# Hybrid Mamba-2 / GLA decoder layer on eight cores: the norm's reciprocal root kept in its PSUM bank, all of xn written by VectorE, and the a_log step placed behind a norm

## The chip, the cores and the metric

The kernel runs on the eight NeuronCores of one Trainium2 chip, each with its own eighth of the tokens and no exchange between cores. The metric is the device time in microseconds of the slowest core. Engines are called PE (TensorE matmul), PEld (its weight load), DVE (VectorE), ACT (ScalarE), POOL (GpSimd) and SP (SyncE), as the profile calls them.

## The reference, cut to what matters

```python
D_MODEL, SEQ, D_FF, EPS = 1024, 2048, 2816, 1e-6
def _rms(x, w):
    xf = x.astype(jnp.float32)
    out = xf * lax.rsqrt(jnp.mean(xf * xf, axis=-1, keepdims=True) + EPS) * w.astype(jnp.float32)
    return out.astype(x.dtype)

def _swiglu(x, w_up, w_down):
    gate, up = jnp.split(x @ w_up, 2, axis=-1)
    return (jax.nn.silu(gate) * up) @ w_down

def _layer(x, ...):
    x = x + 0.5 * _swiglu(_rms(x, g_ffn1), w_ffn1_in, w_ffn1_out)
    mix, new_state = _mixer(_rms(x, g_mix), ...)      # h @ w_in, conv, SSD and GLA scans, @ w_out
    x = x + mix
    x = x + 0.5 * _swiglu(_rms(x, g_ffn2), w_ffn2_in, w_ffn2_out)
    return x, new_state

# after the one layer: y = _rms(x, g_final); inside _mixer: a = -jnp.exp(a_log)
```

There are four norms over the model width: before the first FFN, before the mixer, before the second FFN, and at the end. The change is about how they are evaluated.

## The kernel before, in words

**Tokens and tiles.** A core holds 2176 tokens, in 17 chunks of 128, as `xT` (1024 features = 8 blocks of 128 partitions, tokens in the free dimension, f32). Two halves h are worked one after the other: h = 0 has tiles ti of 512 and 512 tokens, h = 1 has tiles of 384, 384 and 384 (the last one is split in two of 192 at the very end). `X` (`b_xn`) holds the normed activations in bf16, `gT` the FFN's hidden products.

**Units.** `make_order()` writes the whole program as one list of units by hand; each engine walks that list and does its share of each unit. The order is thus the program order on every engine. The dense units are:

- `NS`, `N1`, `N2`: one norm of one tile. `NS` (ACT) squares the 8 blocks of `xT`. `N1` sums them over the partitions by 8 matmuls against a matrix of ones into one PSUM bank (PE), and ACT takes Ln and then Exp with scale -0.5 of it, which gives the reciprocal root in the SBUF tile `rstd` (`b_rstd`). `N2` with kc = 0 to 7 writes block kc of `X` as xT * g * rstd, a SCALAR_TENSOR_TENSOR on DVE. `pooled()` names the blocks (2, 5, 7, or 2, 5) of some tiles that POOL makes instead: for those ACT first writes xT * g to a buffer (`b_buf<-b_x,b_pv`), and POOL multiplies it by `rstd`. The first index of a norm is j: 0 is the first FFN's, 1 the mixer's, 2 the second FFN's. No tile of j = 0 is pooled; the others make 28 blocks of 120 on POOL.
- `YS`, `Y1`, `Y2`: the same for the final norm, with its own table `pooled_end()`.
- `FA`, `FU`, `FB`: gate, up and down products of an FFN. FA and FU are 8 matmuls each, FB is 5 or 6; DVE reads each result from its PSUM bank (for FA after a Tanh on ACT), and an FB result is added into `xT`.
- `GD`, `GK`, `TM` (v, z, g), `QK`, `XB`: the projections of the mixer; `WO` its output product.
- `AX`: ACT takes Exp of `a_log` in place, DVE casts the identity matrix and multiplies the result by -1.

**Interleaving.** `tile_by_tile` and `ahead` put the norm of the tile before among the products of the next tile: NS, two FB (or WO) units, then N1 and the eight N2 woven into the six units that are left. From "FOUR" to "EIGHT", `merge` also weaves in the recurrence (units R, seg, xs, y, att, om, mix and others: the chunk-by-chunk SSD and GLA scans), which PE, DVE, ACT and POOL all share.

**PSUM banks.** There are eight banks, `Dk[0]` to `Dk[7]` (`pd`). `psum()` in `Plan` hands them out to the dense units in turn; before PE writes a bank it waits until the last user's reader is done (`bank_free`). From FOUR to EIGHT the recurrence holds banks 4 to 7, and the dense units turn over banks 0 to 3 alone. An `N1` holds its bank until ACT's Ln has read it: `psum(i, ("ac", c["ac"] + 1))`. Since `rstd` is one tile, Ln of a norm waits until every reader of the norm before is done with it (`i["rstd"]`).

**Lines.** 934: every matmul but a few. 1198: every ACTIVATE. 1455 and 1452: SCALAR_TENSOR_TENSOR and TENSOR_TENSOR of DVE. 1461: DVE with one scalar. 1717: POOL's TENSOR_TENSOR. 1727: POOL's weight loads (`b_ring<-wst`).

## Time and profile before

| what | value |
|---|---|
| time, median of 3 executions | 1432.27 us (1428.62 to 1566.02) |
| the profiled execution | 1428.85 us, span of its slowest core (core 1) 1427.3 us |
| spans of the eight cores in it | 1418.6 to 1427.3 us, mean granted TensorE clock 0.984 to 0.989 |
| PEld, ACT, POOL busy | 721.6 us, 539.1 us, 383.3 us |
| DMA | 173.60 MB at a mean of 122 GB/s |
| POOL, xn blocks | 28 instructions, 34.2 us |
| ACT table loads | 25, of 1283 ns |

The page puts 79% of the chain that ended last on PE and 7% on DVE. In the forty slices of the span PE is at eight tenths or more from the second to the last but one. The chip's clock for TensorE is granted at one of two levels, 2.4 GHz (1.00) and 1.2 GHz (0.50); the row PEclk shows 9 nearly everywhere, so the half level comes only in short stretches. Times in a timeline are in microseconds from the start of the span.

### The profile page before, as it was taken

How to read it: one execution, taken by the hardware profiler on the slowest of the kernel's cores; microseconds unless marked ns; L12 is line 12 of the kernel's file. 1: busy time of each engine (PE TensorE's matmuls, PEld its weight loads, DVE VectorE, ACT ScalarE, POOL GpSimd, SP SyncE). 2: the span in 40 equal slices, each digit the busy share in tenths (PEclk: the TensorE clock that was granted, in tenths of full speed). 3: DMA queues.
4: the chain of work that ended last, by engine and by line, in shares of the span. 5: the costliest groups of instructions: out<-in, count | busy, mean ns of one | idle time of the engine just before them, and what ended most of it. 6: DMA issues, size and time to landing. Idle time of an engine off the chain costs nothing.

```text
span 1427.3 us, 25319 instructions; the slowest of 8 cores (1418.6 to 1427.3 us)
## 1 busy us (share of the span) xinstructions
PE 1357.3 (95%) x7789; PEld 721.6 (51%) x7789; DVE 861.6 (60%) x1613; ACT 539.1 (38%) x1263; POOL 383.3 (27%) x512
## 2 busy tenths in 40 slices
PE   4999999899989999999889998999999999999996
PEld 1344444344456566665445444444454565665664
DVE  1444454456678766776855656767677554454656
ACT  2301001567643234335667654243333432203025
POOL 0010010110334454443610434545444220000002
PEclk9999999899999999999999999999999999999998
DMA  8863543375688866563456863766663433634523
GB/s 192 214 101 61 82 65 64 66 155 135 171 196 229 205 121 123 127 131 90 93 150 154 189 144 59 172 127 123 149 136 65 78 69 55 115 65 88 113 58 133
DMA packets 107953, 173.60 MB, mean 122 GB/s; under 512 B 26392, under 2 KB 63280, under 8 KB 107824
## 3 DMA queue, kind: packets, MB, share of 16 engines
q0 software_dynamic: 26784, 86.16, 37.0%
q1 hardware_dynamic: 81040, 85.84, 19.6%
q8 instruction: 67, 1.10, 0.3%
q14 instruction: 62, 0.51, 0.1%
HBM read 219.95 MB, written 38.16 MB: 181 GB/s over the span
## 4 chain that ended last, share of the span: by engine, by line
PE 79%; DVE 7%; issue 4%; ACT 4%; DMA 4%; POOL 1%; SPq 1%; DVEq 0%; ACTq 0%; POOLq 0%
PE pd L934 78%; DMA b_x<-xT 2%; DVE b_xn L1455 2%; ACT b_buf L1198 1%; DVE b_buf L1455 1%; DMA b_ST<-st_ssd 1%; ACT L1198 1%; DVE b_x L1455 1%; DMA zg_t<-b_buf 1%; DVE b_gT L1452 0%; DVE b_xdt L1452 0%; ACT b_rstd L1198 0%; PE pd L1145 0%; SPq L1984 0%; DVE b_gT L1455 0%
## 5 line engine op out<-in xcount | busy, mean ns | idle before, releaser
L934 PE MATMUL pd<-b_xn,b_ring 128*128 128x384 bf16 (+2 forms) x4040 | 779.3, 351 | 22.8 <-DVE b_xn L1455 15.7
L934 PEld LDWEIGHTS pd<-b_xn,b_ring 128*128 128x128 bf16 (+1 forms) x4040 | 393.5, 98 | 378.9 <-issue 49.9
L934 PE MATMUL pd<-b_gT,b_ring 128*128 128x384 bf16 (+2 forms) x1800 | 336.9, 346 | 1.4 <-DVE b_x L1455 0.7
L1198 ACT ACTIVATE b_buf<-pd 128x384 f32<-128x384 f32 (+1 forms) x268 | 143.3, 538 | 492.1 <-PE pd L934 457.6
L1455 DVE SCALAR_TENSOR_TENSOR b_buf<-b_buf,pd 128x384 f32<-128x384 f32 (+1 forms) x220 | 133.5, 607 | 286.1 <-ACT b_buf L1198 285.9
L1727 POOL DMA_DIRECT2D b_ring<-wst x186 | 104.3, 561 | 678.9 <-PE pd L934 637.4
L934 PEld LDWEIGHTS pd<-b_gT,b_ring 128*128 128x128 bf16 x1800 | 174.4, 99 | 148.9 <-issue 6.1
L1455 DVE SCALAR_TENSOR_TENSOR b_x<-pd,b_x 128x384 f32<-128x384 f32 (+2 forms) x328 | 190.6, 596 | 73.5 <-PE pd L934 72.3
L1452 DVE TENSOR_TENSOR b_gT<-b_buf,pd 128x384 bf16<-128x384 f32 (+1 forms) x220 | 133.4, 606 | 38.0 <-PE pd L934 29.7
L1455 DVE SCALAR_TENSOR_TENSOR b_xn<-b_x,b_pv,b_rstd 128x384 bf16<-128x384 f32 (+1 forms) x92 | 82.8, 930 | 27.4 <-ACT b_rstd L1198 26.0
L934 PE MATMUL pd<-b_ring,b_xn 128*128 128x512 bf16 x408 | 96.7, 386 | 0.5 <-DVE b_x L1455 0.5
L1198 ACT ACTIVATE b_xn<-b_x 128x512 bf16<-128x512 f32 (+1 forms) x96 | 51.1, 570 | 52.9 <-DVE b_x L1452 21.7
L934 PEld LDWEIGHTS pd<-b_ring,b_xn 128*128 128x128 bf16 x408 | 39.6, 99 | 50.9 <-issue 8.7
L934 PE MATMUL pd<-b_mixed,b_ring 128*128 128x384 bf16 (+1 forms) x320 | 59.6, 347 | 0.0
L1455 DVE SCALAR_TENSOR_TENSOR b_buf<-b_gT,b_pv,b_buf 128x384 f32<-128x384 f32 (+2 forms) x72 | 42.4, 615 | 25.9 <-ACT b_buf L1198 22.3
L1455 DVE SCALAR_TENSOR_TENSOR b_gT<-b_gT,b_pv 128x384 f32<-128x384 f32 (+2 forms) x72 | 43.2, 625 | 21.6 <-ACT b_gT L1198 20.9
L1198 ACT ACT_TABLE_LOAD x25 | 32.1, 1283 | 49.5 <-PE pd L934 39.3
L1717 POOL TENSOR_TENSOR b_xn<-b_buf,b_rstd 128x384 bf16<-128x384 f32 (+1 forms) x28 | 34.2, 1237 | 58.4 <-ACT b_buf L1198 58.3
L934 PEld LDWEIGHTS pd<-b_mixed,b_ring 128*128 128x128 bf16 x320 | 31.3, 98 | 27.4
L1389 ACT CAST b_STb<-b_ST 128x512 bf16<-128x512 f32 x16 | 9.9, 618 | 89.4 <-DVE b_ST L1452 89.4
L934 PE MATMUL pd<-b_xn,b_onesb 128*128 128x512 bf16 (+1 forms) x96 | 23.8, 373 | 18.7 <-ACT b_xn L1198 17.0
L1198 ACT ACTIVATE b_dec<-b_bca,b_nac 128x128 bf16<-128x128 f32 x136 | 41.5, 391 | 0.0
(159 smaller groups left out, 1075.6 us busy)
## 6 DMA issues: line engine op xcount, KB each, us to landing
b_ring<-wst POOLq DMA_DIRECT2D x120, 512.0 KB, 6.8
b_ring<-wst POOLq DMA_DIRECT2D x32, 384.0 KB, 6.1
b_ring<-wst POOLq DMA_DIRECT2D x32, 320.0 KB, 5.0
b_bca<-acum_t SPq DMA_DIRECT2D x17, 512.0 KB, 8.3
zg_t<-b_buf SPq DMA_DIRECT2D x28, 256.0 KB, 4.1
b_qkb<-qkb_t SPq DMA_DIRECT2D x17, 384.0 KB, 6.1
b_x<-xT SPq DMA_DIRECT2D x3, 1536.0 KB, 17.4
b_xc<-xc_t SPq DMA_DIRECT2D x17, 256.0 KB, 4.7
```

Of the source, the lines that this page charges most:

```text
L934: return e.matmul(out, lhsT=lhsT, rhs=rhs, start=start, stop=stop)
L1198: return e.activation(out=out, in_=in_, func=func, **kw)
L1389: e.copy(out=STb, in_=ST).then_inc(sem["STb"], 1)
L1452: return e.tensor_tensor(out=out, in0=a, in1=b, op=op)
L1455: return e.scalar_tensor_tensor(out=out, in0=a, scalar=s, in1=b, op0=op0, op1=op1)
L1717: return e.tensor_tensor(out=out, in0=a, in1=b, op=op)
L1727: e.dma_start(out=slotv(s)[:, 0:cols], in_=wst_d[src, :, 0:cols]).then_inc(sem["w%d" % P.place[s]], 16)
```

## The change

1. `pooled()` returns nothing for any tile: DVE makes all 120 blocks of xn, ACT's 28 scaled copies and POOL's 28 products go. `pooled_end()` stays.
2. Ln and Exp of N1 and Y1 write their result into the PSUM bank that holds the sums, and N2 and Y2 on DVE read it there. The SBUF tile `rstd` is written only for the final norm's tiles that POOL shares in, by one more Exp ahead of the one in place; only those wait for the tile's last readers.
3. The bank of a norm is kept from N1 until its last N2 (Y2) is done, and `psum()` passes over kept banks. So one bank fewer turns meanwhile: seven of eight, or three of four. N1 of (2, 0, 0) takes one of the banks 0 to 3.
4. `AX` stands behind the last N2 of (1, 0, 0), not behind its N1.

```diff
 def pooled(j, h, ti):
-    if (j, h) == (0, 0):
-        return (), ()
-    if (j, h, ti) in ((2, 0, 1), (2, 1, 2)):
-        return (2, 5, 7), (0, 1, 2, 3)
-    if (j, h, ti) in ((1, 0, 1), (1, 1, 2)):
-        return (2, 5), (4, 5)
-    if (j, h) == (0, 1):
-        return (), ()
-    return (2, 5, 7), (4, 5, 6, 7)
+    return (), ()
...
-    o.insert(o.index(("N1", 1, 0, 0)) + 1, ("AX",))
+    o.insert(o.index(("N2", 1, 0, 0, 7)) + 1, ("AX",))
...
-        def psum(i, until):
+        kept = []
+
+        def psum(i, until, among=range(8)):
 
             nonlocal turn_b
+            while banks[turn_b % len(banks)] in kept or banks[turn_b % len(banks)] not in among:
+                turn_b += 1
             b = banks[turn_b % len(banks)]
...
+        def factors(i, s, by, kc):
+
+            i["rs"], i["bank"] = s["rs"][by], s["bank"]
+            if by == "dv":
+                s["read"] = c["dv"]
+            if kc == 7:
+                held[s["bank"]] = ("dv", s["read"])
+                kept.remove(s["bank"])
...
-                psum(i, ("ac", c["ac"] + 1))
+                assert not kept
+                psum(i, None, range(4) if u == ("N1", 2, 0, 0) else range(8))
+                kept.append(i["bank"])
...
                 def rsqrt(i, h, ti, gcol):
                     n = xtile(h, ti)[1]
+                    b = Dk[i["bank"]][:, 0:n]
                     at.wait_ge("pe", i["pe"] + 1)
-                    for by, upto in i["rstd"].items():
-                        at.wait_ge(by, upto)
                     at.wait_ge("init", 1)
-                    act(rstd[:, 0:n], Dk[i["bank"]][:, 0:n], AF.Ln, bias=epst, scale=1.0 / D).then_inc(sem["ac"], 1)
+                    act(b, b, AF.Ln, bias=epst, scale=1.0 / D).then_inc(sem["ac"], 1)
                     at.wait_ge("ac", i["ac"] + 1)
-                    act(rstd[:, 0:n], rstd[:, 0:n], AF.Exp, scale=-0.5).then_inc(sem["ac"], 1)
+                    if i["pooled"]:
+                        for by, upto in i["rstd"].items():
+                            at.wait_ge(by, upto)
+                        act(rstd[:, 0:n], b, AF.Exp, scale=-0.5).then_inc(sem["ac"], 1)
+                    act(b, b, AF.Exp, scale=-0.5).then_inc(sem["ac"], 1)
...
-                    stt(X[:, kc, xsl], xT[:, kc, gsl], pv[:, g:g + 1], rstd[:, 0:n], ALU.mult, ALU.mult).then_inc(sem["dv"], 1)
+                    stt(X[:, kc, xsl], xT[:, kc, gsl], pv[:, g:g + 1], Dk[i["bank"]][:, 0:n], ALU.mult, ALU.mult).then_inc(sem["dv"], 1)
```

**Place 1, DVE, the norm (1, 0, 0) among the last FB units of the first FFN.** `b_x<-pd,b_x` is an FB's reader, `b_xn<-b_x,b_pv,b_rstd` an N2, and the CAST with the TENSOR_SCALAR on `b_pv` is AX. Before:

```order
L1455 SCALAR_TENSOR_TENSOR b_x<-pd,b_x 128x512 x10
L1555 CAST b_identb<-b_cst 128x128
L1461 TENSOR_SCALAR b_pv<-b_pv 128x8
L1455 SCALAR_TENSOR_TENSOR b_x<-pd,b_x 128x512
L1455 SCALAR_TENSOR_TENSOR b_xn<-b_x,b_pv,b_rstd 128x512
L1455 SCALAR_TENSOR_TENSOR b_x<-pd,b_x 128x512
```

The same place in the changed kernel:

```order
L1468 SCALAR_TENSOR_TENSOR b_xn<-b_x,b_pv,pd 128x512
L1468 SCALAR_TENSOR_TENSOR b_x<-pd,b_x 128x512
L1468 SCALAR_TENSOR_TENSOR b_xn<-b_x,b_pv,pd 128x512 x2
L1468 SCALAR_TENSOR_TENSOR b_x<-pd,b_x 128x512
L1468 SCALAR_TENSOR_TENSOR b_xn<-b_x,b_pv,pd 128x512
L1468 SCALAR_TENSOR_TENSOR b_x<-pd,b_x 128x512
L1468 SCALAR_TENSOR_TENSOR b_xn<-b_x,b_pv,pd 128x512
L1468 SCALAR_TENSOR_TENSOR b_x<-pd,b_x 128x512
L1468 SCALAR_TENSOR_TENSOR b_xn<-b_x,b_pv,pd 128x512 x2
L1568 CAST b_identb<-b_cst 128x128
L1474 TENSOR_SCALAR b_pv<-b_pv 128x8
```

AX's two rows moved from ahead of the first N2, and of the FB reader before it, to behind the eighth; and DVE has the blocks 2, 5 and 7 of this tile, too.

**Place 2, PE, the norm (1, 1, 0) among FB units of the second half (four banks turn).** Numbers are those of the PSUM banks. The row with `b_onesb` is N1; the rows `x5` are FB units 2 to 7 of tile 1, then units 0 and 1 of tile 2; the last row is N1 of (1, 1, 1). Before:

```order
L934 MATMUL pd3<-b_xn,b_onesb 128x384 x8
L934 MATMUL pd0<-b_gT,b_ring 128x384 x5
L934 MATMUL pd1<-b_gT,b_ring 128x384 x5
L934 MATMUL pd2<-b_gT,b_ring 128x384 x5
L934 MATMUL pd3<-b_gT,b_ring 128x384 x5
L934 MATMUL pd0<-b_gT,b_ring 128x384 x5
L934 MATMUL pd1<-b_gT,b_ring 128x384 x5
L934 MATMUL pd2<-b_gT,b_ring 128x384 x5
L934 MATMUL pd3<-b_gT,b_ring 128x384 x5
L934 MATMUL pd0<-b_xn,b_onesb 128x384 x8
```

In the changed kernel:

```order
L944 MATMUL pd0<-b_xn,b_onesb 128x384 x8
L944 MATMUL pd1<-b_gT,b_ring 128x384 x5
L944 MATMUL pd2<-b_gT,b_ring 128x384 x5
L944 MATMUL pd3<-b_gT,b_ring 128x384 x5
L944 MATMUL pd1<-b_gT,b_ring 128x384 x5
L944 MATMUL pd2<-b_gT,b_ring 128x384 x5
L944 MATMUL pd3<-b_gT,b_ring 128x384 x5
L944 MATMUL pd0<-b_gT,b_ring 128x384 x5
L944 MATMUL pd1<-b_gT,b_ring 128x384 x5
L944 MATMUL pd2<-b_xn,b_onesb 128x384 x8
```

The norm's bank was written again by the fourth FB unit behind N1 and waited for Ln; now units 5, 6 and 7 turn over three banks, and unit 0 of the next tile is the first to write the norm's bank, behind its eighth N2. At the next norm (bank 2) it is GD, seven units behind N1, that writes the bank again.

**Place 3, PE, the norm (1, 1, 2) among the mixer's projections of h = 1.** The first row is its N1, then GK twice (`b_wgk2s`), a v unit and QK. Before:

```order
L934 MATMUL pd2<-b_xn,b_onesb 128x384 x8
L934 MATMUL pd3<-b_gT,b_wgk2s 128x384
L934 MATMUL pd0<-b_gT,b_wgk2s 128x384
L934 MATMUL pd1<-b_ring,b_xn 128x512 x8
L934 MATMUL pd2<-b_xn,b_ring 128x384 x8
```

In the changed kernel:

```order
L944 MATMUL pd1<-b_xn,b_onesb 128x384 x8
L944 MATMUL pd2<-b_gT,b_wgk2s 128x384
L944 MATMUL pd3<-b_gT,b_wgk2s 128x384
L944 MATMUL pd0<-b_ring,b_xn 128x512 x8
L944 MATMUL pd1<-b_xn,b_ring 128x384 x8
```

QK, four units behind N1, writes the norm's bank in both; before, that bank was free once Ln had read it, now once the eighth N2 is done.

## Rows read from the trace of the kernel before

**Rows 1.** The page, busy time, share of the span and instructions by engine
```profile
PE 1357.3 (95%) x7789; PEld 721.6 (51%) x7789; DVE 861.6 (60%) x1613; ACT 539.1 (38%) x1263; POOL 383.3 (27%) x512
```
**Rows 2.** Waits: who waited for whom, us in total, times, longest us
```profile
PE pd L934 <- DVE b_xn L1455: 15.7, 22, 2.6
```
**Rows 3.** Tile b_x on DVE: duration ns min/median/max, first and last start
```profile
L1455 DVE SCALAR_TENSOR_TENSOR b_x<-pd,b_x x328: 342/558/693, 79.8 to 1416.0; 128x384 f32<-128x384 f32 x92, 128x512 f32<-128x512 f32 x64, 128x192 f32<-128x192 f32 x8
L1455 DVE SCALAR_TENSOR_TENSOR b_xn<-b_x,b_pv,b_rstd x92: 602/746/3780, 20.1 to 1156.9; 128x384 bf16<-128x384 f32 x55, 128x512 bf16<-128x512 f32 x37
```
**Rows 4.** Groups by line and form: busy us, mean ns | idle before, releasers
```profile
L1455 DVE SCALAR_TENSOR_TENSOR b_x<-pd,b_x 128x384 f32<-128x384 f32 x184 | 98.6, 554 | 33.9 <-PE pd L934 33.2
L1455 DVE SCALAR_TENSOR_TENSOR b_xn<-b_x,b_pv,b_rstd 128x384 bf16<-128x384 f32 x55 | 45.6, 857 | 8.3 <-ACT b_rstd L1198 6.9 <-PE pd L934 1.4
L1455 DVE SCALAR_TENSOR_TENSOR b_xn<-b_x,b_pv,b_rstd 128x512 bf16<-128x512 f32 x37 | 37.3, 1039 | 19.1 <-ACT b_rstd L1198 19.1
L1717 POOL TENSOR_TENSOR b_xn<-b_buf,b_rstd 128x384 bf16<-128x384 f32 x17 | 20.0, 1189 | 35.5 <-ACT b_buf L1198 35.4
```
**Rows 5.** Timelines of ACT, DVE, PE: start, length, what [idle before]; norm (1, 0, 0)
```profile
262.31 0.63 ACT L1198 ACTIVATE b_rstd<-b_rstd 128x512 f32<-128x512 f32 x1
...
264.98 0.17 DVE L1461 TENSOR_SCALAR b_pv<-b_pv 128x8 f32<-128x8 f32 x1 [5.62 <-ACT b_pv L1198]
...
265.70 2.95 DVE L1455 SCALAR_TENSOR_TENSOR b_xn<-b_x,b_pv,b_rstd 128x512 bf16<-128x512 f32 x1
268.57 0.68 DVE L1455 SCALAR_TENSOR_TENSOR b_x<-pd,b_x 128x512 f32<-128x512 f32 x1
269.17 0.74 DVE L1455 SCALAR_TENSOR_TENSOR b_xn<-b_x,b_pv,b_rstd 128x512 bf16<-128x512 f32 x1
...
268.79 0.38 PE L934 MATMUL pd<-b_xn,b_ring 128*40 128x512 bf16 x1 [2.16 <-DVE b_xn L1455]
...
274.43 1.01 PE L934 MATMUL pd<-b_xn,b_ring 128*40 128x512 bf16 x2 [0.84 <-DVE b_xn L1455]
```
**Rows 6.** Windows: us; busy of PE, PEld, DVE, ACT, POOL; granted clock, DMA share, GB/s
```profile
269.54:279.78 10.24, 7.96 (x18) 2.39 (x19) 4.74 (x8) 4.08 (x7) 0.00 (x0) 0.50 0.29 52
...
842.98:846.39 3.41, 3.37 (x9) 1.25 (x10) 0.23 (x1) 2.22 (x4) 0.00 (x0) 0.50 0.47 91
863.46:866.87 3.41, 3.33 (x17) 1.67 (x18) 3.37 (x6) 0.00 (x0) 0.00 (x0) 0.50 0.20 46
```
**Rows 7.** Timelines of DVE, PE, ACT and PE: norms (2, 0, 0) and (2, 0, 1)
```profile
835.97 3.78 DVE L1455 SCALAR_TENSOR_TENSOR b_xn<-b_x,b_pv,b_rstd 128x512 bf16<-128x512 f32 x1
...
843.02 7.42 PE L934 MATMUL pd<-b_xn,b_ring 128*128 128x512 bf16 x26 [1.26 <-DVE b_xn L1455]
...
855.41 1.93 ACT L1198 ACTIVATE b_buf<-b_x,b_pv 128x512 f32<-128x512 f32 x3
...
863.54 0.59 PE L934 MATMUL pd<-b_xdt,b_dec 128*128 128x64 bf16 x8 [4.02 <-DVE b_xdt L1452]
```
**Rows 8.** Timelines of PE, DVE and ACT: norms (1, 1, 0) to (1, 1, 2)
```profile
680.50 1.97 PE L934 MATMUL pd<-b_gT,b_ring 128*128 128x384 bf16 x10 [0.44 <-DVE b_x L1455]
...
683.65 0.61 DVE L1455 SCALAR_TENSOR_TENSOR b_xn<-b_x,b_pv,b_rstd 128x384 bf16<-128x384 f32 x1
...
686.17 0.58 ACT L1198 ACTIVATE b_rstd<-pd,b_epst 128x384 f32<-128x384 f32 x1 [1.82 <-POOL b_xn L1717]
...
692.05 1.46 PE L934 MATMUL pd<-b_xn,b_ring 128*40 128x384 bf16 x8 [1.35 <-DVE b_x L1455]
...
697.91 1.46 PE L934 MATMUL pd<-b_xn,b_onesb 128*128 128x384 bf16 x8
...
702.53 4.17 PE L934 MATMUL pd<-b_xn,b_ring 128*128 128x384 bf16 x24
...
709.33 0.39 PE L934 MATMUL pd<-b_xdt,b_dec 128*128 128x64 bf16 x8 [0.79 <-DVE b_xdt L1452]
```
**Rows 9.** Timeline of ACT: table load ahead of Ln of the norm (0, 1, 2)
```profile
397.59 1.28 ACT L1198 ACT_TABLE_LOAD   x1 [3.98 <-DVE b_xn L1455]
```

More of the change, by code:

```diff
@@ L549, in __init__ @@
                 self.recs_from[u[1]] = [held[b] for b in (4, 5, 6, 7)]
+                assert not [b for b in kept if b > 3]
             elif k == "EIGHT":
@@ L564, in __init__ @@
                 i["sq"] = self.at[("NS" if k == "N1" else "YS",) + u[1:]]["ac"]
-                psum(i, ("ac", c["ac"] + 1))
+                assert not kept
+                psum(i, None, range(4) if u == ("N1", 2, 0, 0) else range(8))
+                kept.append(i["bank"])
                 c["pe"] += 1
-                c["ac"] += 2
                 i["pooled"] = {}
                 kcs, bufs = pooled(*u[1:]) if k == "N1" else pooled_end(*u[1:])
+                c["ac"] += 3 if kcs else 2
+                i["rs"] = {"dv": c["ac"], "gx": i["ac"] + 2}
                 for n, kc in enumerate(kcs):
@@ L577, in __init__ @@
                 j, h, ti, kc = u[1:]
-                i["rs"] = self.at[("N1", j, h, ti)]["ac"] + 2
+                s = self.at[("N1", j, h, ti)]
                 i["sq"] = self.at[("N1", j, h, ti)]["pe"] + 1
@@ L583, in __init__ @@
                 c[by] += 1
+                factors(i, s, by, kc)
                 rread[by] = c[by]
@@ L587, in __init__ @@
                 h, ti, kc = u[1:]
-                i["rs"] = self.at[("Y1", h, ti)]["ac"] + 2
+                s = self.at[("Y1", h, ti)]
                 i["x"] = self.xready[(h, ti, kc)]
@@ L596, in __init__ @@
                 c[by] += 1
+                factors(i, s, by, kc)
                 rread[by] = c[by]
@@ L1486, in Y2 @@
                     at.wait_ge("ac", i["rs"])
-                    stt(o[:, 0:n], xT[:, kc, gsl], pv[:, PV_GF + kc:PV_GF + kc + 1], rstd[:, 0:n], ALU.mult, ALU.mult).then_inc(sem["dv"], 1)
+                    stt(o[:, 0:n], xT[:, kc, gsl], pv[:, PV_GF + kc:PV_GF + kc + 1], Dk[i["bank"]][:, 0:n], ALU.mult, ALU.mult).then_inc(sem["dv"], 1)
                 def FA(i, f, h, g, m, ti):
```

## The prediction, made before the changed kernel had run

> **What bounds the kernel now.** I read the page first: PE is busy for 1357.3 of the span's 1427.3 us [rows 1], so everything that any edit can give lies in the 70 us in which PE stands, in what its clock loses, and nowhere else. Next, the list of waits: PE waits 22 times for a block of xn that DVE writes, 15.7 us in all [rows 2]. Those are the waits that this change touches. The reader is to see that they are few, and that they cluster at the norms. Third, the view of one tile: the N2 instruction takes 602 ns at least and 3780 ns at most, while the FB reader, which has the same shape but takes one of its two inputs from PSUM, never takes more than 693 ns in 328 executions [rows 3]. By form that is a mean of 857 ns (384 columns) and 1039 ns (512) for N2, against 554 ns for the reader at 384 [rows 4]. An N2 is long just where a GpSimd instruction runs, and GpSimd's own xn block takes 1189 ns [rows 4].
>
> By the Trainium skill (SBUF — State Buffer, Who interferes with whom) a VectorE instruction with two SBUF inputs and a GpSimd instruction that reads SBUF exclude each other for their whole length, and a VectorE instruction with one SBUF input is not affected. The trace agrees: 3780 ns at most for the one kind, 693 ns for the other.
>
> **The price of the new N2.** With the factor in PSUM, N2 has the form of the FB reader: I take 0.55 us at 384 columns and 0.69 us at 512, each about 0.09 less when they follow one another (the reader at 268.57 starts 0.60 ahead of the next instruction [rows 5]), so 0.46 and 0.60. An undisturbed N2 of before comes to 0.53 and 0.66, so the form itself gives 0.07. All of them: 48 blocks of 512 and 72 of 384 make 48 x 0.69 + 72 x 0.55 = 73 us, against 83 us for the 92 of before (45.6 + 37.3, [rows 4]). DVE does 28 more blocks in 10 us less. The bounds: at best this; at worst the present means, where 28 more blocks cost DVE 28 x 0.95 = 27 us.
>
> The Trainium skill (VectorE: DVE Perf Modes, The TRN2 errata) states the opposite sign: 58 cycles of fixed cost for an SBUF source, 120 for a PSUM source. An estimate by that page: 65 ns more per block instead of 48 to 70 ns less; over the 48 blocks on which PE waits below that would take some 5 us from my result, 1424 in place of 1419. The trace has 554 ns for the reader from PSUM against 602 ns for the shortest N2, so the sum goes by the trace.
>
> The removed ACT copies, three of 1.93 us together [rows 7], matter only where something queues behind them on ACT. The two ACT steps now write PSUM; they read it at 0.58 today [rows 8] and I leave their price as it is (plus or minus 0.1).
>
> **The sum, place by place.** Positive is time saved.
>
> *Norm (1, 0, 0).* Exp is done at 262.94, but DVE stands 5.62 us for a_log's Exp, AX ends at 265.15, the first N2 then takes 2.95, and PE's last two matmuls of GD run at 274.43 to 275.44 [rows 5]. In the changed kernel the first N2 starts at about 263.0. Behind it stand eight N2 and five FB readers, 13 x 0.60 = 7.8, so the last block is there at 270.9 and GD ends at 271.2: 4.2 saved. These waits also cost clock: from 269.54 to 279.78 it is granted at 0.50 [rows 6], the half level after PE had stood for most of five us. At half rate 10.24 us of work that PE bounds cost about 5.1. PE will still be paced by N2 through GD, so I expect a third of the stretch to stay: 3.4 saved (0 to 5.1).
>
> *Norms (2, 0, 0) and (2, 0, 1).* The third N2 takes 3.78, a GpSimd block on either side, and PE starts FA's last two matmuls at 843.02 [rows 7]. Undisturbed, the last N2 follows WO's last reader by 1.2 and is there at 839.9: 3.3 saved. Next, PE stands 4.02 before the recurrence's y, for `b_xdt` [rows 7]: that instruction waits on DVE behind an FA reader and N2s, the FA reader behind a Tanh, the Tanh behind the three copies of 1.93. Without the copies and with N2s of 0.60 I get 2.7 less there. Each of the two waits is followed by 3.41 us at 0.50 [rows 6], 1.7 each; both should go: 3.4 (0 to 3.4). Together 9.4.
>
> *Norm (0, 1, 2).* Ln's table load stands 3.98 until DVE's last N2 of the norm before has read `rstd` [rows 9]; with a bank of its own that wait goes, some 2 us, and the N2s behind it are not disturbed. PE is short of work there only in part: 2 (0 to 4).
>
> *Elsewhere.* Two further norms with PE paced by eight N2: 8 x 0.07 each, 1.1. The end, where Y2 is cheaper by 0.07 over 14 blocks while tiles shared with GpSimd wait for one more Exp (0.4): 0.9 (0 to 3). AX behind the norm costs nothing: its results are used only by the recurrence, later.
>
> Gains: 7.6 + 9.4 + 2 + 2 = 21.
>
> *The cost: the kept bank.* Between FOUR and EIGHT only four banks turn, and the norm now keeps one until its eighth N2. At (1, 1, 0) unit 0 of the next tile writes that bank, and PE began it at 680.50. DVE's last N2 of before ended at 683.65 + 0.61 = 684.26 [rows 8]; with three more blocks (1.38) and about 0.8 less for price and disturbance it ends at 684.9. So PE stands from 680.7 to 685.0. Two FB units (0.81 each) and N1 bring the sums to 688.1. Ln of before started at 686.17, after 1.82 of waiting for GpSimd [rows 8]; it now starts at 688.2, the first N2 at 689.5. Eight N2, five readers and two others (0.86) take 13 x 0.46 + 0.86 = 6.9: 696.4. GD, which writes this norm's bank, started at 692.05: 4.4 late. The third N1, at 697.91 before, comes at 702.2; its N2s start at 704.9, eight of them and two GK readers take 4.7, and QK starts at 709.7 against 702.53. That is 7.2 late, of which the present wait of 0.79 at 709.33 is taken back [rows 8]: 6.5 (2 to 7.2). Three new waits of 3 to 4.3 us; the present one of 4.02 was followed by one half-rate stretch of 3.41 [rows 6], so I add two of those, 3.4 (0 to 8). At (2, 1, 0) and (2, 1, 1) eight banks turn: PE gets back to the kept bank after seven units of 1.3 (a third of 4.17, [rows 8]) = 9.1, and the norm takes 2.8 + 14 x 0.46 = 9.2 with the readers between: 0.5 each, 1. Cost: 10.9.
>
> **Sum.** 21 - 10.9 = 10 saved. The profiled execution took 1428.85, so 1419. The median of the runs shown is 1432.27, its lowest 1428.62; the profiled one stands at the low end, and half the change is 0.7% either way.
>
> **The rivals.**
>
> *The kept bank takes everything (not faster, or slower): 0.17.* The mechanism is that of 680 to 710 alone. For it speaks that every link there is serial. Against it: one wait of 4.02 cost only 3.41 us of half rate. Its price: 7.2 of standing, three stretches of 6.8 at half rate (10), 1.5 in the second FFN: 19; with the clock gains of 268 and 842 at their low end (gains 14) the time is 1434. It decides from the point at which PE loses over 21 us in all there. The Trainium skill (TensorE: Matmul & The Clock Gate, A second HAM failure mode: psum-queue depth-cycling) names short idle times of PE between groups, while PSUM banks are cycled, as a cause of lost clock; no row of the kernel before shows such a stretch with four banks.
>
> *The waits at the kept bank are covered: 0.15.* PE already waits in that stretch (0.44, 1.35, 0.79, [rows 8]) and DVE is quicker afterwards. Then 3 in place of 10.9 is lost: 1411.
>
> *N2 is not cheaper from PSUM: 0.08.* If GpSimd's other instructions still hold it, or PSUM is dearer, 28 blocks more on DVE cost it up to 27 us, a third of it on PE's path: the gains halve, the cost rises by 5: about 1434. Against it stands the maximum of 693 [rows 3].
>
> **How the numbers follow.** The forecast, 1414 to 1425, has 0.60; the covered bank (1407 to 1413) 0.15, the kept bank that takes all (1427 to 1438) 0.17, the dear N2 0.08. The range is 1408 to 1431: it leaves out the ends of the two costly cases and the far end of the covered one. 2% is about what a measurement of this kernel can tell from no change, 29 us. No case reaches that: the highest gains I can put together (9.3 + 9.4 + 4 + 4 = 27, no cost) fall short of it, and a loss of 29 needs the costs of two rivals. So faster 0.03, same 0.94, slower 0.03.
>
> **What would show it.** In the changed kernel's profile: N2 with `pd` as source at 554 and 690 ns, at most 0.7; no half-rate stretch of 10 us at 269; FA's wait at 843 and y's wait at 863 down to about 1; GD's end 4 us earlier. On the other side, PE waits of 3 to 4 us for DVE's `b_xn` before an FB unit near 670, before GD and before QK, with half-rate stretches behind them. If those waits are absent, or N2 has maxima above one us, the step is wrong.

## The result, and the profile after

| | before | changed |
|---|---|---|
| median (6 runs each) | 1431.08 us | 1438.97 us (1438.0 to 1442.73) |
| ratio | 1 | 1.0068 (95%: 1.0056 to 1.0080) |
| profiled execution / span of its slowest core | 1428.85 / 1427.3 us (core 1) | 1438.56 / 1437.0 us (core 5) |

By the ratio the kernel got 9.7 us slower. By the bound of 2% that is the same, but the forecast was 1419 with a range up to 1431, so it missed on the slow side by 20 us.

The page of the changed kernel, busy time by engine, answers to [rows 1]:

```profile
PE 1360.7 (95%) x7789; PEld 722.3 (50%) x7789; DVE 851.4 (59%) x1641; ACT 523.5 (36%) x1238; POOL 342.8 (24%) x484
```

DVE executes 28 instructions more in 10 us less, as foreseen, and ACT and POOL have less to do. PE does the same matmuls. So the loss is not more work; it must lie in where PE stands and in the clock behind it. PE's waits by what ended them (us in total, times, longest), against [rows 2]:

```profile
PE pd L944 <- DVE b_xn L1468: 24.9, 25, 4.5
PE pd L944 <- ACT b_xn L1208: 15.0, 4, 7.2
PE pd L944 <- DVE b_buf L1468: 6.6, 5, 4.1
```

The waits for DVE's `b_xn` have grown from 15.7 to 24.9 us though an xn block is made sooner than before, and there is a new one of 4.1 us for `b_buf`, the final norm's output. The four waits for ACT's `b_xn` are old ones (17.0 us before).

The view of one tile, N2 in all its executions (ns least/median/most), and the groups by form (busy us, mean ns), against [rows 3, 4]:

```profile
L1468 DVE SCALAR_TENSOR_TENSOR b_xn<-b_x,b_pv,pd x120: 602/611/751, 19.7 to 1163.1; 128x384 bf16<-128x384 f32 x72, 128x512 bf16<-128x512 f32 x48
...
L1468 DVE SCALAR_TENSOR_TENSOR b_xn<-b_x,b_pv,pd 128x384 bf16<-128x384 f32 x72 | 41.0, 608 | 6.9 <-ACT pd L1208 3.6 <-PE pd L944 3.2
L1468 DVE SCALAR_TENSOR_TENSOR b_xn<-b_x,b_pv,pd 128x512 bf16<-128x512 f32 x48 | 33.7, 743 | 19.5 <-ACT pd L1208 18.6 <-ACT b_pv L1208 0.9
```

N2 is never longer than 751 ns; but it is 608 and 743 ns, not 554 and 690.

Timeline of PE on the slowest core: the norm (1, 0, 0), then the four-bank stretch (first an FB unit in the middle, then FB unit 0 of the next tile, GD, QK), then the norms (2, 0, 0) and (2, 0, 1), then (2, 1, 0) and (2, 1, 1), then the end. Columns are start, length, what, and in brackets the idle time before it and what ended it:

```profile
266.51 0.38 PE L944 MATMUL pd<-b_xn,b_ring 128*40 128x512 bf16 x1 [0.70 <-DVE b_xn L1468]
267.77 0.38 PE L944 MATMUL pd<-b_xn,b_ring 128*40 128x512 bf16 x1 [0.88 <-DVE b_xn L1468]
269.02 0.38 PE L944 MATMUL pd<-b_xn,b_ring 128*40 128x512 bf16 x1 [0.88 <-DVE b_xn L1468]
...
672.65 1.96 PE L944 MATMUL pd<-b_gT,b_ring 128*128 128x384 bf16 x10 [1.27 <-DVE b_x L1468]
679.10 3.36 PE L944 MATMUL pd<-b_gT,b_ring 128*128 128x384 bf16 x10 [4.49 <-DVE b_xn L1468]
693.28 2.50 PE L944 MATMUL pd<-b_xn,b_ring 128*40 128x384 bf16 x8 [3.72 <-DVE b_xn L1468]
708.49 6.83 PE L944 MATMUL pd<-b_xn,b_ring 128*128 128x384 bf16 x24 [3.49 <-DVE b_xn L1468]
...
847.49 0.38 PE L944 MATMUL pd<-b_xn,b_ring 128*128 128x512 bf16 x1 [0.30 <-DVE b_xn L1468]
848.15 5.56 PE L944 MATMUL pd<-b_xn,b_ring 128*128 128x512 bf16 x25 [0.28 <-DVE b_xn L1468]
...
863.95 0.39 PE L944 MATMUL pd<-b_xdt,b_dec 128*128 128x64 bf16 x8 [0.63 <-DVE b_xdt L1465]
...
870.04 0.38 PE L944 MATMUL pd<-b_qz,b_kt 128*128 128x128 bf16 x4 [1.33 <-DVE b_t L1465]
871.95 1.44 PE L944 MATMUL pd<-b_xn,b_ring 128*128 128x512 bf16 x3 [1.53 <-DVE b_xn L1468]
...
1139.06 1.46 PE L944 MATMUL pd<-b_mixed,b_ring 128*128 128x384 bf16 x8 [0.56 <-DVE b_xn L1468]
1151.48 0.81 PE L944 MATMUL pd<-b_xn,b_ring 128*128 128x384 bf16 x4 [0.56 <-DVE b_xn L1468]
...
1411.78 0.96 PE L944 MATMUL pd<-b_gT,b_ring 128*128 128x192 bf16 x5 [4.08 <-DVE b_buf L1468]
```

At 269 PE waits less than a microsecond each time, where it waited 2.16 [rows 5]. The three waits at the kept bank are there, 4.49, 3.72 and 3.49. The y's wait of 4.02 [rows 7] has become 0.63, but six us later two new ones of 1.33 and 1.53 follow. And at 1411.78 an FB unit of the last tile stands 4.08 for a bank: it is the one that Y1 of tile 0 keeps until its eighth Y2.

Windows on the same core: us; busy of PE, PEld, DVE, ACT, POOL; granted clock, DMA share, GB/s; against [rows 6]:

```profile
269.00:273.70 4.70, 4.39 (x12) 1.60 (x13) 0.75 (x3) 0.86 (x2) 0.00 (x0) 0.64 0.87 128
676.47:683.30 6.83, 4.20 (x14) 1.99 (x15) 4.63 (x11) 1.05 (x2) 0.98 (x2) 0.50 0.00 0
693.54:696.95 3.41, 3.41 (x11) 1.22 (x9) 0.00 (x0) 1.51 (x4) 0.00 (x0) 0.50 0.20 40
707.19:714.02 6.83, 5.53 (x18) 2.36 (x19) 2.44 (x5) 0.65 (x2) 0.00 (x0) 0.50 0.27 71
672.00:716.00 44.00, 31.63 (x146) 15.13 (x147) 24.92 (x52) 17.06 (x40) 9.83 (x12) 0.81 0.34 72
871.03:877.86 6.83, 5.91 (x14) 2.10 (x15) 3.44 (x6) 2.37 (x8) 1.60 (x2) 0.50 0.11 40
```

The same 44 us of the kernel before:

```profile
672.00:716.00 44.00, 38.81 (x230) 19.88 (x228) 33.73 (x56) 31.23 (x78) 23.16 (x23) 1.00 0.40 85
```

PE stands 12.4 us of 44 where it stood 5.2, and 17.07 us go by at the half level (0.50) where there were none; on the other seven cores it is 13.7 or 17.1 us. In 13.1 of these 17.07 us PE was busy (4.20 + 3.41 + 5.53), work that takes half as long at the full level. The clock of 0.64 in the 4.70 us from 269.00 means that one stretch of 3.41 us at the half level is left there, of 10.24 before; four cores have one and four have none.

To see where a difference arises I subtracted, for the same matmul on the same core, its start in the kernel before from that in the changed one, and took the median over the cores whose matmul records are complete. Positive is late, in us; the heads are times in the kernel before. Here are all runs; their ratios are to the kernel before, with 95% intervals. Where the text below compares standing or busy time "over the same matmuls", it is taken in the same way.

| kernel | 290 | 660 | 712 | 740 | 820 | 890 | 1300 | end | ratio |
|---|---|---|---|---|---|---|---|---|---|
| changed | -6.5 | -6.1 | 7.4 | 7.7 | 7.7 | 4.6 | 4.9 | 8.5 | 1.0068 (1.0056 to 1.0080) |
| 1 no GpSimd xn | -4.1 | -2.6 | -1.3 | -0.7 | -0.7 | -2.0 | -2.3 | -2.1 | 0.9977 (0.9967 to 0.9987) |
| 2 factor in PSUM | -2.2 | -0.7 | 8.4 | 9.6 | 9.6 | 4.2 | 4.6 | 8.2 | 1.0037 (1.0024 to 1.0050) |
| 3 AX alone | -3.0 | -3.2 | -3.4 | -2.4 | -2.4 | -3.1 | -3.1 | -3.4 | 0.9983 (0.9972 to 0.9993) |
| 4 no PSUM factor | -5.1 | -0.9 | 0.4 | 1.4 | 1.4 | 0.5 | -0.6 | -0.6 | 0.9976 (0.9966 to 0.9985) |
| 5 as 4, bank held | -4.9 | -3.0 | 11.8 | 11.7 | 11.7 | 12.2 | 11.8 | 11.8 | 1.0077 (1.0065 to 1.0090) |
| 6 four-bank norms by SBUF | -5.5 | -4.3 | -3.0 | 1.8 | 1.8 | -3.1 | -2.8 | 0.9 | 0.9996 (0.9986 to 1.0006) |
| 7 final norm by SBUF | -5.2 | -7.3 | 6.2 | 6.5 | 6.5 | 3.9 | 4.6 | 4.8 | 1.0091 (1.0052 to 1.0129) |
| 8 both by SBUF | -4.2 | -1.1 | 0.3 | 5.1 | 5.1 | 1.4 | 0.8 | 0.8 | 0.9964 (0.9952 to 0.9975) |
| 9 bank back late | -4.4 | -8.3 | -11.0 | -11.0 | -11.0 | -15.9 | -16.3 | -12.8 | 0.9927 (0.9915 to 0.9939) |
| 10 as 8, turn | -6.6 | -7.9 | -6.5 | -6.1 | -6.1 | -10.0 | -9.7 | -9.7 | 0.9943 (0.9928 to 0.9958) |
| 11 as 10, GpSimd | -6.4 | -6.8 | -6.0 | -5.5 | -5.5 | -11.1 | -9.2 | -9.5 | 0.9932 (0.9919 to 0.9944) |
| 12 as 9, final by SBUF | -4.9 | -2.0 | -4.5 | -4.1 | -4.1 | -8.2 | -8.0 | -7.8 | 0.9916 (0.9901 to 0.9930) |

Each row is one profiled execution, so its end may differ from the timed ratio by some us (row 12 was a long execution, row 9 lost less around 475 than most). What a step between two columns shows is firmer, and the ratios decide. The ratios leave out executions in which the cores of one die had a lower granted clock than the others (one of the six of the kernel before, so its median stands too high and the medians differ by 7.9 us only), which also hit the profiled execution of run 2, so that its row is the median of two cores on the other die. Two long executions (1450.54 and 1456.02 us) that stayed in make the interval of run 7 wide.

The changed row reads: 6.5 gained by 290, 13.5 lost between 660 and 712, 3.1 gained between 820 and 890, 3.6 lost at the end.

### The profile page after: what moved, and what is told of

It is laid out like the page before. It is cut to its first block, busy times and chain, and to the rows that moved or that the text cites. A ratio compares the mean times of both kernels' runs of the same rounds, so it can differ in the third digit from the quotient of the medians.

```text
span 1437.0 us, 25174 instructions; the slowest of 8 cores (1426.6 to 1437.0 us)
## 1 busy us (share of the span) xinstructions
PE 1360.7 (95%) x7789; PEld 722.3 (50%) x7789; DVE 851.4 (59%) x1641; ACT 523.5 (36%) x1238; POOL 342.8 (24%) x484
## 4 chain that ended last, share of the span: by engine, by line
PE 78%; DVE 7%; issue 4%; DMA 4%; ACT 3%; POOL 1%; SPq 1%; DVEq 0%; ACTq 0%; POOLq 0%
PE pd L944 78%; DMA b_x<-xT 2%; DVE b_xn L1468 2%; DVE b_buf L1468 1%; ACT b_buf L1208 1%; DMA b_qkb<-qkb_t 1%; DMA b_SG<-st_gla 1%; DVE b_x L1468 1%; DMA zg_t<-b_buf 1%; ACT L1208 0%; DVE b_gT L1465 0%; DVE b_xdt L1465 0%; PE pd L1155 0%; ACT b_dec L1208 0%; DVE b_mtok L1468 0%
## 5 line engine op out<-in xcount | busy, mean ns | idle before, releaser
L944 PE MATMUL pd<-b_gT,b_ring 128*128 128x384 bf16 (+2 forms) x1800 | 338.0, 346 | 11.7 <-DVE b_buf L1468 5.9
L1468 DVE SCALAR_TENSOR_TENSOR b_xn<-b_x,b_pv,pd 128x384 bf16<-128x384 f32 (+1 forms) x120 | 74.8, 662 | 26.4 <-ACT pd L1208 22.2
L1465 DVE TENSOR_TENSOR b_x<-pd,b_x 128x384 f32<-128x384 f32 (+1 forms) x40 | 24.3, 610 | 25.0 <-PE pd L944 25.0
```

The costliest lines, as they stand in the source:

```text
L944: return e.matmul(out, lhsT=lhsT, rhs=rhs, start=start, stop=stop)
L1465: return e.tensor_tensor(out=out, in0=a, in1=b, op=op)
L1468: return e.scalar_tensor_tensor(out=out, in0=a, scalar=s, in1=b, op0=op0, op1=op1)
```

## The experiments

**1 and 2: the two parts alone.** Run 1 keeps `pooled()` empty and has the factor in SBUF; run 2 has the old table and the factor in the kept bank. AX stands in its old place in both. The switch, used in all that follows, is a function `form`, "sb" for the old way and "ps" for the new:

```diff
-                psum(i, None, range(4) if u == ("N1", 2, 0, 0) else range(8))
-                kept.append(i["bank"])
+                if i["form"] == "sb":
+                    psum(i, ("ac", c["ac"] + 1))
+                else:
+                    psum(i, None, range(4) if u == ("N1", 2, 0, 0) else range(8))
+                    kept.append(i["bank"])
```

> Part 1 of the change alone: DVE writes all 120 blocks of xn, the factor stays in SBUF, no bank is kept, AX stands where it stood. Theory A (the kept bank is what costs): 1424 us, ratio to before 0.995 (0.992 to 0.998). PE waits before FB, GD and QK between 678 and 712 us are under 1.5 us each, no stretch of more than 3.41 us at the half clock there; the gains at 835 to 870 us are kept, since no GpSimd xn runs beside N2; that at 269 us is about half (N2 no longer takes 2.95, but AX is still ahead). Theory B (the 28 more blocks on DVE are what costs, wherever the factor lies): 1437 us, ratio 1.004, with waits of 2 to 4 us for xn between 678 and 712 us.

> Part 2 alone: the factor in its PSUM bank, which is kept until the last N2; GpSimd makes its 28 blocks as before (from a second Exp into SBUF), AX stands where it stood. Theory A (the kept bank costs by its being kept): 1437 us, ratio 1.004 (1.001 to 1.007): waits of 2 to 4 us for DVE between 678 and 712 us and at 1410 us stay, though three blocks less stand on DVE. N2 takes 608 and 743 ns also beside GpSimd's blocks. Theory B (what makes the wait long is DVE's three more blocks): the waits halve, 1430 us, ratio 0.999.

Measured: 1428.59 us (0.9977) and 1436.21 us (1.0037). Theory B falls for both: with all 28 blocks more on DVE, run 1 loses 1.3 us between 660 and 712; with none of them, run 2 loses 9.1 there. The waits of run 2 at the same three places (PE, timeline of core 1):

```profile
679.87 3.36 PE L962 MATMUL pd<-b_gT,b_ring 128*128 128x384 bf16 x10 [2.92 <-DVE b_xn L1494]
693.94 1.46 PE L962 MATMUL pd<-b_xn,b_ring 128*40 128x384 bf16 x8 [2.75 <-DVE b_xn L1494]
706.93 5.52 PE L962 MATMUL pd<-b_xn,b_ring 128*128 128x384 bf16 x24 [2.91 <-DVE b_xn L1494]
```

Three blocks less on DVE shorten each wait by 0.6 to 1.6 us and leave the rest. Run 1 gained about 4 us less than theory A wanted; it lacks them in part between 820 and 890 (1.3 gained), of which more below. Before GD and QK it has no wait, but one of 2.07 us for an FB reader (`b_x`) at 687, more than theory A allowed. Its N2, with the factor in SBUF and no xn on GpSimd, and that of run 2 (core 1), from PSUM with GpSimd's blocks beside it:

```profile
L1486 DVE SCALAR_TENSOR_TENSOR b_xn<-b_x,b_pv,b_rstd x120: 601/618/3308, 20.5 to 1156.9; 128x384 bf16<-128x384 f32 x72, 128x512 bf16<-128x512 f32 x48
```

```profile
L1494 DVE SCALAR_TENSOR_TENSOR b_xn<-b_x,b_pv,pd x92: 604/612/752, 19.3 to 1156.3; 128x384 bf16<-128x384 f32 x55, 128x512 bf16<-128x512 f32 x37
```

The long one of run 1 lies beside a GpSimd product of the recurrence (timeline of DVE and POOL):

```profile
836.90 3.31 DVE L1486 SCALAR_TENSOR_TENSOR b_xn<-b_x,b_pv,b_rstd 128x512 bf16<-128x512 f32 x1
...
837.08 2.01 POOL L1748 TENSOR_TENSOR b_bca<-b_bca,b_cst 128x1024 f32<-128x1024 f32 x1
839.04 0.61 POOL L1748 TENSOR_TENSOR b_eqk<-b_qkb 128x256 f32<-128x256 f32 x1
```

So taking xn off GpSimd ends only a part of the disturbance, and reading the factor from PSUM ends all of it, even with GpSimd's xn blocks in place. By the Trainium skill (SBUF — State Buffer, Who interferes with whom) a VectorE instruction with two SBUF inputs contends with a GpSimd instruction that reads SBUF, and one with at most one SBUF input, outside the 2-port modes, does not; 3308 against 752 ns agrees.

**3 and 4: AX.** Run 3 is the kernel before with AX moved; run 4 is run 1 with AX moved.

```diff
-    o.insert(o.index(("N1", 1, 0, 0)) + 1, ("AX",))
+    o.insert(o.index(("N2", 1, 0, 0, 7)) + 1, ("AX",))
```

> The kernel before with AX moved behind the last N2 of the norm (1, 0, 0), nothing else. Theory A: the first N2 starts at 263 and not at 265.7 us, PE's waits at 268 to 275 us shrink by 2 to 3 us and nothing is late elsewhere: 1428.5 us, ratio 0.998 (0.996 to 0.999). Rival (the first N2 just meets GpSimd's block and waits there): no more than 0.5 us, ratio 1.000.

> Parts 1 and 4 of the change without parts 2 and 3: no GpSimd xn, AX behind the norm (1, 0, 0), the factor in SBUF and no bank kept anywhere. Theory A (AX is worth the 2.4 us by which the changed kernel leads the run of part 1 alone at 290 us): 1426 us, ratio to before 0.996 (0.994 to 0.998). Rival (that lead comes from the factor in PSUM, not from AX): 1428.6 us, ratio 0.998.

Measured: 1429.55 us (0.9983) and 1428.13 us (0.9976). AX alone is worth 2.4 us (1.0 to 4.0), and PE is 3.0 us earlier at 290, as theory A said. On top of run 1 it advances PE by 1.0 us at 290, but the ratio (0.9976 against 0.9977) doesn't show it: theory A of run 4, which wanted 2.4 us, wasn't borne out, though its range holds the number. The changed kernel's other 1.4 us at 290 come from the PSUM form or from scatter between executions; that stays open.

**5: holding the bank without using it.** All factors in SBUF as in run 4, but the norms (1, 1, 0) to (1, 1, 2) keep their bank from N1 to the last N2, and nobody reads it.

```diff
+def form(u):
+    return 'hold' if u[:3] == ('N1', 1, 1) else 'sb'
```

("hold" keeps the bank as "ps" does, while Ln, Exp and N2 go through `rstd` as with "sb".)

> The kernel without any PSUM factor, in which only the norms (1, 1, 0) to (1, 1, 2) keep their bank from N1 to the last N2 though nobody reads it there: the factor is in SBUF. So N2 itself is the same in both. Theory A (keeping one of four banks is the whole cost): the waits of 3 to 4.5 us before FB, GD and QK are back with the half clock behind them, 10 us more than without, 1436 us, ratio to before 1.004 (1.001 to 1.006). Theory B (reading and writing the bank in PSUM is part of the cost): at most 5 us more than without, 1431 us, ratio 1.000.

Measured: 1442.01 us (1.0077), 14.5 us over run 4 (0.0101 x 1431). The timeline of PE:

```profile
683.60 3.36 PE L954 MATMUL pd<-b_gT,b_ring 128*128 128x384 bf16 x10 [4.51 <-DVE b_xn L1486]
698.33 2.72 PE L954 MATMUL pd<-b_xn,b_ring 128*40 128x384 bf16 x8 [4.15 <-DVE b_xn L1486]
714.60 5.85 PE L954 MATMUL pd<-b_xn,b_ring 128*128 128x384 bf16 x24 [4.61 <-DVE b_xn L1486]
```

Theory A, and by more than it asked. The cost is the holding. From 660 to 712 it loses 13.5 us more than run 4, as much as the changed kernel loses there in all, so what the bank is used for adds nothing that these runs can tell.

**6, 7 and 8: the old form at the costly places.** The changed kernel with `form` giving "sb" for the four-bank norms (6), for the final norm (7), for both (8):

```diff
+def form(u):
+    return 'sb' if u[0] == 'Y1' or u[:3] == ('N1', 1, 1) else 'ps'
```

> The changed kernel, but the three norms (1, 1, 0) to (1, 1, 2), where four banks turn, take the factor through SBUF and give their bank back after Ln; GpSimd still makes no xn. Theory A: the waits of 4.49, 3.72 and 3.49 us before FB, GD and QK go, the half clock with them: 12 us less than the changed kernel, 1427 us, ratio to before 0.997 (0.994 to 0.999). Theory B (DVE's nine more blocks there cost it): 3 us less at most, 1436 us, ratio 1.004.

> The changed kernel, but the final norm (Y1, Y2) takes the factor through SBUF and gives its bank back after Ln. Theory A: the wait of 4.08 us at 1411.78 us (the last tile's FB unit 4 before the bank that Y1 of tile 1 kept) goes, and what follows it: 4 us less than the changed kernel, 1435 us, ratio to before 1.003 (1.001 to 1.005). Rival (the tail is bounded by the chain of FB's readers, Y2 and the stores on DVE, so that PE's wait is hidden behind them): no less than 1438 us, ratio 1.006.

> The changed kernel, but the factor goes through SBUF and the bank is given back after Ln both in the norms (1, 1, 0) to (1, 1, 2), where four banks turn, and in the final norm. Theory A: the two gains add up: 3.5 us less than with the four-bank norms alone, 1428 us, ratio to before 0.997 (0.995 to 0.999), and as the PSUM form is no cheaper (608 and 743 ns against 602 and 745), it is not below the kernel without any PSUM factor by more than 1 us. Rival (an N2 from PSUM is cheaper where it paces PE): 3 us below that kernel.

Measured: 1432.02 us (0.9996), 1453.28 us (1.0091, 1.0052 to 1.0129), 1426.59 us (0.9964). By the ratios run 6 is 10.3 us below the changed kernel (0.0072 x 1431): theory A in the main, though just outside its range, and its loss from 660 to 712 is 1.3 us in place of 13.5. The end: from 6 to 8 it is 4.6 us, with intervals that don't touch, and from 1300 to the end PE loses 3.7 us in row 6, nothing in rows 7 and 8. So Y1's kept bank costs about 4 us. The ratio of run 7 taken alone would speak for the rival; its interval is too wide to decide. Run 8 lies 1.7 us below run 4, within both intervals, but it pays for something else. Rows 6 and 8 lost 4.8 us each between 712 and 740 that no one had expected:

```profile
735.07 3.28 PE L954 MATMUL pd<-b_xn,b_ring 128*128 128x384 bf16 x13 [2.09 <-ACT b_mixed L1458]
```

Run 10 below takes this loss away, and is then 4.7 us below run 4 (0.9943 against 0.9976), with intervals that don't touch. The PSUM form does gain something, and the table says where: from 820 to 890, at the norms (2, 0, 0) and (2, 0, 1), every run with their factor in PSUM gains 2.6 to 5.6 us, every run with it in SBUF (1, 3, 4, 5) between 1.3 and -0.5. N2 isn't cheaper there when undisturbed; what is gone are the N2s of over 3 us.

**9: the bank comes back two units later.** The changed kernel; nothing of the work or the forms is touched, only which bank the next units take where four turn, and with it the banks of all units behind them:

```diff
                 held[s["bank"]] = ("dv", s["read"])
-                kept.remove(s["bank"])
+                if len(banks) == 4:
+                    late.append(2)
+                else:
+                    kept.remove(s["bank"])
...
             turn_b += 1
+            if late:
+                late[0] -= 1
+                if not late[0]:
+                    late.pop()
+                    kept.pop()
```

> The changed kernel with one difference: where four banks turn, the norm's bank comes back into the turn two units after its last N2, so that FB unit 0 and 1 of the next tile (GD and what follows, QK and what follows) take banks whose readers stand ahead of the last N2s on DVE. N2, its bank and the order on every engine are the same. Theory A (PE stands because the very next unit falls on the kept bank): the waits of 4.49, 3.72 and 3.49 us fall to 1 to 2 us each, 6 us less than the changed kernel, 1433 us, ratio to before 1.002 (1.000 to 1.005). Theory B (DVE's row of N2s is what PE waits for, whatever bank is next; three banks are too few): at most 2 us less, 1437 us, ratio 1.005.

Measured: 1420.5 us (0.9927), 18.5 us below the changed kernel's median, three times what theory A asked. Of this 16.2 us arise between 660 and 712 (2.7 gained in place of 13.5 lost), 1.8 between 820 and 890. Timeline of PE from 668 to 709, all its waits of 0.3 us or more, and the window of 44 us:

```profile
674.13 1.96 PE L962 MATMUL pd<-b_gT,b_ring 128*128 128x384 bf16 x10 [1.38 <-DVE b_x L1494]
676.63 0.97 PE L962 MATMUL pd<-b_gT,b_ring 128*128 128x384 bf16 x5 [0.54 <-DVE b_x L1494]
678.54 0.97 PE L962 MATMUL pd<-b_gT,b_ring 128*128 128x384 bf16 x5 [0.94 <-DVE b_x L1494]
709.07 1.46 PE L962 MATMUL pd<-b_xn,b_ring 128*128 128x384 bf16 x8 [0.60 <-ACT b_buf L1381]
```

```profile
672.00:716.00 44.00, 39.11 (x233) 20.11 (x232) 32.52 (x69) 26.07 (x69) 13.20 (x16) 1.00 0.43 100
```

Theory B falls: one bank fewer turns for longer than in the changed kernel, the row of N2s on DVE is the same, and PE has no wait of 0.3 us or more for them. What cost 13.5 us was that the very next unit fell on the one bank whose reader stood last in DVE's queue. That made PE and DVE take turns: in the changed kernel DVE, too, stands after each of PE's waits (timeline of DVE):

```profile
677.82 1.13 DVE L1468 SCALAR_TENSOR_TENSOR b_xn<-b_x,b_pv,pd 128x384 bf16<-128x384 f32 x2
680.97 0.56 DVE L1468 SCALAR_TENSOR_TENSOR b_x<-pd,b_x 128x384 f32<-128x384 f32 x1 [2.02 <-PE pd L944]
```

With two more units ahead of the collision PE works through the N2s, and the clock stays at 1.00 on all eight cores.

**10 and 11: the phase of the turn, and GpSimd again.** Run 10 is run 8 with the four banks of the dense units first in the turn at each EIGHT; run 11 gives GpSimd the blocks 2, 5, 7 of (2, 0, 0) and (2, 0, 1) again.

```diff
-                banks = list(range(8))
+                banks = [banks[(turn_b + k) % 4] for k in range(4)] + [4, 5, 6, 7]
+                turn_b = 0
```

> The kernel with the four-bank norms and the final norm in SBUF form, in which, at the first EIGHT, the four banks of the dense units come first in the turn (oldest first) and the four that the recurrence gives back behind them. In the run without it, the first unit behind EIGHT falls on bank 6, which the recurrence's last chunk still holds, and PE loses 4 to 5 us between 712 and 740 us that the changed kernel doesn't lose. Theory A (the phase of the turn, shifted by the kept banks that it passes over, does this): 4 us less, 1422.5 us, ratio to before 0.994 (0.992 to 0.996). Rival (the loss is a state of the clock that follows any wait there): no less than 1426 us, ratio 0.997.

> The same, and GpSimd makes blocks 2, 5 and 7 of the norms (2, 0, 0) and (2, 0, 1) again, from a second Exp into SBUF, while DVE's N2s read the factor in PSUM. Theory A (with N2 from PSUM GpSimd's blocks don't disturb DVE, and relieve it beside the recurrence): PE gains 5.6 us between 820 and 890 us, as in the run of part 2 alone, not 3: 2 us less than without, 1420.5 us, ratio 0.993. Rival (the more ACT and GpSimd steps give it back): 1424 us, ratio 0.995.

Measured: 1423.55 us (0.9943), 3.0 us below run 8, with intervals that just overlap; the step from 712 to 740 is 0.4 in place of 4.8 us, as theory A said. Passing over a kept bank shifts every later choice: in runs 6 and 8 the first unit behind EIGHT fell on bank 6, which the recurrence was still using, in run 10 on bank 2. Over the same matmuls (712 to 740) PE stands 5.6 us in run 6 and 3.0 in run 10; the rest of the loss is busy time at the half level. Run 11: 1421.36 us (0.9932), 1.6 us less, unclear by the intervals. The step from 820 to 890 is -5.6 against -3.9 us, as said.

**12: the two best together.** Run 9 with the final norm in SBUF form (`form` gives "sb" for Y1).

> The kernel with the late return of the bank where four banks turn, and with the final norm in SBUF form (its bank back after Ln). Theory A (the bank that Y1 of the last but one tile keeps costs PE the waits of 4.08 and 2.50 us at 1395 and 1404 us in the run with the late return alone, of which 3.5 us reach the end): 1417 us, ratio to before 0.990 (0.988 to 0.992). Rival (the end is bounded by DVE's and ACT's own chain): 1420.5 us, ratio 0.993, as without.

Measured: 1417.96 us (0.9916, 0.9901 to 0.9930), the fastest of all, within the range of theory A; against run 9 (0.9927) the ratio alone doesn't decide. But the waits of 4.08 and 2.50 us at the end are gone, and from 1300 to the end it loses 0.2 us where run 9 loses 3.5. It beats the kernel before by 0.84%.

## Why the prediction was wrong

It forecast -10 us against the profiled execution; the table's first row has 8.5. Step by step (positive is time lost):

| step | predicted | measured in the changed kernel |
|---|---|---|
| norm (1, 0, 0) | -7.6 | -6.5 |
| norm (0, 1, 2) | -2 | +0.4 (290 to 660) |
| kept bank, 680 to 710, standing | +6.5 | +8.3 (13.6 against 5.3 over the same matmuls, 660 to 712) |
| the clock there | +3.4 | about +5.2 (13.5 - 8.3) |
| norms (2, 0, 0), (2, 0, 1), standing | -6.0 | -2.5 (5.4 against 7.9 over the same matmuls, 820 to 890) |
| the clock there | -3.4 | about -0.6 |
| (2, 1, 0), (2, 1, 1) | +1 | +1.5 (1110 to 1200) |
| two norms paced by a cheaper N2 | -1.1 | 0, N2 isn't cheaper |
| the end | -0.9 | +3.6 |

**Right: the mechanism of the kept bank and its three places.** Three waits of 3 to 4.3 us were predicted; 4.49, 3.72 and 3.49 came. The standing that this adds was put 1.8 us too low. At the norm (1, 0, 0) a third of the half-rate stretch was to stay, and 3.41 of 10.24 us did. The second FFN's two waits came too (0.56 each, 0.5 said), with some luck: the working there has 9.2 against 9.1 us, which is 0.1 each. AX costs nothing and its move helps (run 3). The contention ended: no N2 over 751 ns.

**Wrong 1: the step "The end ... 0.9", by 4.5 us.** I followed the kept bank of the norms through the program and not that of Y1, which the change keeps by the same line, so that the term holds nothing for it. Y1 of tile 0 (h = 1) takes bank 0; after seven other banks block 1 of the last FB group of the last tile's first half is next to write it, and waits 4.08. At 1420.74 the same happens once more, 1.59 us, with the bank of Y1 of tile 1. Runs 7, 8 and 12, without the kept bank there, don't lose this time.

**Wrong 2: the clock at the kept bank, mis-sized by about 2 us.** "The present wait of 4.02 was followed by one half-rate stretch of 3.41, so I add two of those." Two stretches for three waits had no reason of its own; the three waits of 3.5 to 4.5 us brought 6.83 + 3.41 + 6.83 = 17.07 us at the half level. The rival of the bank that takes everything had 17 us for this place (7.2 + 10); 13.5 came. By the Trainium skill (TensorE: Matmul & The Clock Gate, A second HAM failure mode: psum-queue depth-cycling) a kernel that cycled through PSUM banks had a clock that went up and down because PE was idle for short times between its groups of matmuls. This case agrees with the part on idle time: run 9 cycles through three banks for longer than the changed kernel, without the long waits, and its clock stays at 1.00 from 672 to 716.

**Wrong 3: the norms (2, 0, 0) and (2, 0, 1), by 6.3 us.** The step that failed is the y's wait, "Without the copies and with N2s of 0.60 I get 2.7 less there", and the clock with it. The other wait did shrink. FA's were three in the kernel before, the third of 1.26 in [rows 7], the first two here:

```profile
839.90 0.38 PE L934 MATMUL pd<-b_xn,b_ring 128*128 128x512 bf16 x1 [1.04 <-DVE b_xn L1455]
841.16 0.59 PE L934 MATMUL pd<-b_xn,b_ring 128*128 128x512 bf16 x2 [0.88 <-DVE b_xn L1455]
```

These 3.2 us became 0.30 and 0.28: 2.6 less. The y's 4.02 became 0.63, but that time only moved. There is 0.38 ahead of it, and behind it 0.18, 1.33 and, for the bank that the norm (2, 0, 1) keeps, 1.53: 4.05 in all. Something like it stayed in every run in which these norms were changed: run 1, which keeps no bank, stands 1.31, 0.18, 1.35 and 2.14 (PE, the last two),

```profile
865.60 0.38 PE L954 MATMUL pd<-b_qz,b_kt 128*128 128x128 bf16 x4 [1.35 <-DVE b_t L1483]
871.58 0.22 PE L954 MATMUL pd<-b_vt,b_attT 128*128 128x128 bf16 x1 [2.14 <-DVE b_attT L1483]
```

and run 2, with three blocks of each norm on GpSimd, stands 2.80, 0.63, 0.18 and 0.88 (core 1, the first):

```profile
861.40 1.89 PE L962 MATMUL pd<-b_xn,b_ring 128*128 128x512 bf16 x8 [2.80 <-DVE b_buf L1494]
```

Run 2 still gains 5.4 in place of 3.1 us from 820 to 890. Its standing over the same matmuls is nearly that of the changed kernel (5.2 and 5.4 us); the difference is the clock. Two stretches of 3.41 us at the half level lay there before; the changed kernel has 3.4 or 6.8 us by core, run 2 none on any core. So here the three blocks on DVE cost clock and not standing; why the clock falls with one set of waits and not with the other stays open.

**Wrong 4: the price of N2, 0.07 us a block.** I took the FB reader's 554 ns, since that also has one PSUM input. N2 from PSUM takes 608 and 743 ns, what an undisturbed N2 from SBUF took (602 ns at least, [rows 3]). The reader and N2 differ in more than the source of one input: the third operand and the bf16 output; which of these makes the 54 ns wasn't tried. The step was worth 1 to 2 us over the gains and the cost, an estimate from 0.07 us a block. The Trainium skill (VectorE: DVE Perf Modes, The TRN2 errata) gives a fixed 58 cycles with an SBUF source and 120 with a PSUM source. The trace doesn't show that difference either: N2 takes 602 ns at least in both forms. The rival "not cheaper from PSUM" was right on the price; its cost, DVE busier by up to 27 us, didn't come (DVE is busy 10 us less), so that its 1434 lies near the result is luck.

**Wrong 5: norm (0, 1, 2), 2 us.** Up to 660 nothing came of it. ACT's wait for DVE's last N2 [rows 9] is gone; the same table load now waits for PE, 2 us less:

```profile
386.41 1.28 ACT L1208 ACT_TABLE_LOAD   x1 [2.04 <-PE pd L944]
```

Over the matmuls of 385 to 425 the changed kernel is 1.3 us shorter than before, but run 3, which changes nothing at this norm, is 0.9 shorter. Other waits between 290 and 660 (two for `b_attT` and `b_mixed` at 409 and 475) vary by 1 to 3 us between executions. No run isolates the step, so this stays open.

The rival "the kept bank takes everything" (1427 to 1438, at 1434; chance 0.17) came nearest: 1438.97 lies one us above it. Its mechanism alone doesn't carry it: the loss at 680 to 710 was 13.5, under the 21 us from which it was said to decide. Of the 18.5 us between forecast and result 3.6 come from the kept bank of the norms, 4.5 from the end, 6.3 from the norms (2, 0, 0) and (2, 0, 1), 2.4 from the norm (0, 1, 2), and the rest from small terms. That two forecasts of 1434 lie near is thus in good part luck.
